# A fourth Strassen quad in every second feed-forward chunk, and the chunk loop written out

## What was changed

Odd chunks take four k pairs as quads instead of three, so that a chunk has 4 quads and 8 plain steps (24 places) where an even one has 3 quads and 10 plain steps (22 places). The order of the steps stands in two strings: G is a plain gate step, U a plain up step, S a quad, and the digit is the k pair. The even order is that of before. The loops over pairs of chunks are replaced by chunks written out, on all engines. The combination and the SiLU get places of their own for each kind of chunk. The sums of activations are made for four k pairs, the fourth in tiles of its own (`s3h`, `s3l`).

```diff
-QUAD_AT = (3, 9, 14)
-CHUNK = CHUNK_RAW + QUADS * (QUAD_PARTS - 2)
-GATE_STEPS = {0: 3, 1: 4, 2: 5, 7: 6, 8: 7}
-UP_STEPS = {13: 3, 18: 4, 19: 5, 20: 6, 21: 7}
+FORMS = QUADS + 1
+FFN_ORDER = ("G3 G4 G5 S0 G6 G7 S1 U3 S2 U4 U5 U6 U7", "G4 G5 S0 G6 S1 G7 U4 S2 U5 S3 U6 U7")
+for c in range(NFC):
+    CHUNK_AT.append(len(FFN))
+    for name in FFN_ORDER[c % 2].split():
...
-UNITS_AT, P1_AT, COMBINED, SILU_AT = 2, 17, 18, 21
+UNITS_AT = 2
+P1_AT, COMBINED, SILU_AT = (18, 20), (19, 21), (21, 23)
...
-            chunk(0)
-            with pe.Fori(0, (NFC - 1) // PAIR) as i:
-                for c in range(1, PAIR + 1):
-                    chunk(c, i * PAIR)
+            for c in range(NFC):
+                chunk(c)
...
-            nc.scalar.activation(ahi[:, 0:KS * QUADS:KS, P:2 * P], asum[:, 0], ACT.Copy)
-            nc.scalar.activation(sfh[:].rearrange("p f n m -> p (f n m)"),
-                                 asum[:, 1:QUAD_PARTS].rearrange("p f n m -> p (f n m)"), ACT.Copy).then_inc(s_hi, 1)
+            nc.scalar.activation(ahi[:, 0:KS * QUADS:KS, P:2 * P], asum[:, 0, 0:QUADS], ACT.Copy)
+            nc.scalar.activation(sfh[:], asum[:, 1:QUAD_PARTS, 0:QUADS], ACT.Copy)
+            nc.scalar.activation(s3h[:], asum[:, :, QUADS], ACT.Copy).then_inc(s_hi, 1)
...
-                dve.wait_ge(unit_hi, U_H3 + QUADS)
+                dve.wait_ge(unit_hi, U_H3 + FORMS)
...
+                vec.tensor_tensor(s3l[:], asum[:, :, QUADS], s3h[:].bitcast(f32), ALU.subtract).then_inc(s_lo, 1)
...
+            for c in range(NFC):
+                for p in range(CHUNK_AT[c + 1] - CHUNK_AT[c]):
...
+                    chunk_split(CHUNK_AT[c] + p + LEAD)
...
+                    if c > 0 and p == 0:
+                        up(c - 1)
+                    if p == COMBINED[c % 2]:
+                        combine(c)
```

More of the change, by code:

```diff
@@ L61 @@
 QUADS = 3
+FORMS = QUADS + 1
 QUAD_PARTS = 4
-QUAD_AT = (3, 9, 14)
 CHUNK_RAW = 2 * SPG
-CHUNK = CHUNK_RAW + QUADS * (QUAD_PARTS - 2)
-GATE_STEPS = {0: 3, 1: 4, 2: 5, 7: 6, 8: 7}
-UP_STEPS = {13: 3, 18: 4, 19: 5, 20: 6, 21: 7}
-RAW_DONE = (1, 2, 3, None, 6, 8, 9, None, 12, 14, None, 17, 19, 20, 21, 22)
-SUMMED = {3: 3, 7: 6, 10: 9}
-V_DN = J_FF + NFC * CHUNK
+FFN_ORDER = ("G3 G4 G5 S0 G6 G7 S1 U3 S2 U4 U5 U6 U7", "G4 G5 S0 G6 S1 G7 U4 S2 U5 S3 U6 U7")
+FFN = []
+FFN_TILES = []
+CHUNK_AT = []
+LAST_QUAD_AT = []
+for c in range(NFC):
+    CHUNK_AT.append(len(FFN))
+    for name in FFN_ORDER[c % 2].split():
+        kind, s = name[0], int(name[1:])
+        if kind == "S":
+            q = len([1 for place in FFN if place[4] == 0])
+            last_quad = len(FFN)
+            FFN += [(len(FFN_TILES), kind, s, q, part) for part in range(QUAD_PARTS)]
+            FFN_TILES += [(c, 0, s), (c, 1, s)]
+        else:
+            FFN.append((len(FFN_TILES), kind, s, None, None))
+            FFN_TILES.append((c, "GU".index(kind), s))
+    LAST_QUAD_AT.append(last_quad)
+CHUNK_AT.append(len(FFN))
+FFN_SUMS = 3 * len([1 for place in FFN if place[4] == 0])
+V_DN = J_FF + len(FFN)
 DOWN_QUADS = 8
@@ L102 @@
 GAINS_AT = {PAIR_AT[1] + 2: 0, PAIR_AT[1] + 3: 1, GROUP_END[2] + 3: 2}
-UNITS_AT, P1_AT, COMBINED, SILU_AT = 2, 17, 18, 21
-PAIR = 2
-DOWN_SUMS = 3 * QUADS * NFC
+UNITS_AT = 2
+P1_AT, COMBINED, SILU_AT = (18, 20), (19, 21), (21, 23)
+DOWN_SUMS = FFN_SUMS
 C_MIX, C_XATTN, C_MEM, C_FFN = 0, KD, 2 * KD, 3 * KD
@@ L261, in build @@
         fat = [shared]
+        fourth_at = [fat[0] + 4 * (FF // P - 2 * KS) * SEQ]
+        s3h = sb("s3h", [P, QUAD_PARTS, P], f32r, at=fourth_at)
+        s3l = sb("s3l", [P, QUAD_PARTS, P], f32r, at=fourth_at)
         fhi = sb("fhi", [P, FF // P, SEQ], f32r, at=fat)
+        assert fourth_at[0] <= fat[0]
         flo = sb("flo", [P, FF // P, SEQ], f32r, at=fat)
@@ L268, in build @@
         sfl = sb("sfl", [P, 3, QUADS, P], f32r, at=fat)
-        form_at = [fat[0] - 2 * 3 * QUADS * P * 4 - 4 * 3 * TT * GC]
-        araw = sb("araw", [P, QUADS, KS, TT, P], at=form_at)
-        asum = sb("asum", [P, QUAD_PARTS, QUADS, P], at=form_at)
+        form_at = [fat[0] - 2 * 3 * QUADS * P * 4 - 4 * (3 * TT * GC + 2 * KS * SEQ)]
+        araw = sb("araw", [P, FORMS, KS, TT, P], at=form_at)
+        asum = sb("asum", [P, QUAD_PARTS, FORMS, P], at=form_at)
         assert form_at[0] <= fat[0] - 2 * 3 * QUADS * P * 4
@@ L354, in unit_bank @@
             return 6 if u % 2 == 0 else 7 if u < U_FF - 1 else 1
[L356 to L364, removed]
         @block.sync
@@ L385, in _ @@
                     sp.dma_start(tile_pair(raw, s), stream[i * RING + s]).then_inc(w_loaded[s], 16)
[L386 to L393, removed]
+            for j in range(RING):
+                sp.wait_ge(lo_ready, J_FF + j - RING + 1)
+                sp.dma_start(tile_pair(raw, j), stream[J_FF + j]).then_inc(w_loaded[j], 16)
+            for i, (r, kind, s, q, part) in enumerate(FFN):
+                if part == 1:
+                    sp.wait_ge(w_sums, 3 * q + 3)
+                elif part == 2:
+                    r += 1
+                    sp.wait_ge(lo_ready, J_FF + i + 1)
+                elif part is None:
+                    sp.wait_ge(lo_ready, J_FF + i + 1)
+                else:
+                    continue
+                j = J_FF + r + RING
+                if j < J_DN:
+                    sp.dma_start(tile_pair(raw, j), stream[j]).then_inc(w_loaded[j % RING], 16)
             for j in range(RING):
@@ L737, in quad_weights, with quad_part @@
                 return ([b[:, v % RING, half * GC:(half + 1) * GC] for b in (whi, wlo)] for half in range(2))
-            def quad_part(c, ci, n, part):
-                v = J_FF + c * CHUNK + QUAD_AT[n] + part
-                opens, closes = n == 0, n == QUADS - 1
+            def quad_part(c, i):
+                v, (r, kind, n, q, part) = J_FF + i, FFN[i]
+                opens, closes = n == 0, i - part == LAST_QUAD_AT[c]
                 left, right = quad_weights(v)
@@ L748, in s_form @@
                 def s_form(f):
+                    if n == QUADS:
+                        return [b[:, f, :] for b in (s3h, s3l)]
                     if f == 0:
@@ L751, in s_form @@
                     return [b[:, f - 1, n, :] for b in (sfh, sfl)]
-                pe.wait_ge(lo_ready, ci * CHUNK + (v + 1))
+                pe.wait_ge(lo_ready, v + 1)
                 if part == 0:
@@ L765, in quad_part @@
                     if opens:
-                        pe.wait_ge(unit_lo, ci * 2 + (U_FF + 2 * c - 1))
+                        pe.wait_ge(unit_lo, U_FF + 2 * c - 1)
                     product(6, s_form(2), left, opens, closes)
@@ L769, in quad_part, with chunk @@
                 done.then_inc(step_used, 1)
[L771 to L783, removed]
+            def chunk(c):
+                for i in range(CHUNK_AT[c], CHUNK_AT[c + 1]):
+                    p, (r, kind, s, q, part) = i - CHUNK_AT[c], FFN[i]
                     if c == 0 and p == 1:
@@ L789, in chunk @@
                     if c > 0 and p == UNITS_AT:
[L790 to L794, removed]
+                        ffn_unit(2 * (c - 1))
+                        ffn_unit(2 * (c - 1) + 1)
+                    if kind == "G":
                         if p == 0:
-                            bank_free(G_FF + 2 * c, ci)
+                            bank_free(G_FF + 2 * c)
@@ L797, in chunk @@
                         if c == 0:
                             pe.wait_ge(unit_lo, U_H3 + s + 1)
[L799 to L806, removed]
@@ L808, in ffn_unit @@
-            def ffn_unit(n, ci):
-                await_out(pe, G_FF + 1 + 2 * (n // 2), ci)
-                pe.wait_ge(unit_lo, ci * 2 + (U_FF + n - 1))
+                        step(J_FF + i, 0, KS * s, ahi, alo, G_FF % 2, p == 0, False)
+                    if kind == "S":
+                        if part == 0 and s == 0:
+                            bank_free(G_FF + 2 * c + 1)
+                            if c == 0:
+                                pe.wait_ge(s_lo, 1)
+                                pe.wait_ge(unit_lo, U_FF - 2)
+                        quad_part(c, i)
@@ L812, in ffn_unit @@
+                    if kind == "U":
+                        opens = "U" not in [place[1] for place in FFN[CHUNK_AT[c]:i]]
+                        if opens:
+                            pe.wait_ge(unit_lo, U_FF + 2 * c)
+                        step(J_FF + i, 0, KS * s, ahi, alo, (G_FF + 1) % 2, (False, opens), s == SPG - 1)
+            def ffn_unit(n):
+                await_out(pe, G_FF + 1 + 2 * (n // 2))
+                pe.wait_ge(unit_lo, U_FF + n - 1)
                 unit(U_FF + n, fact, KS * (n % 2))
-            chunk(0)
@@ L859, in _ @@
                 if i == LEAD:
-                    ffn_unit(2 * (NFC - 1), 0)
-                    ffn_unit(2 * (NFC - 1) + 1, 0)
+                    ffn_unit(2 * (NFC - 1))
+                    ffn_unit(2 * (NFC - 1) + 1)
                 if i == FIRST_QUAD[0]:
@@ L901, in unit @@
                 else:
```

(138 more changed lines are left out.)

## What the kernel has to compute

```python
def swiglu(h, w_gate, w_up, w_down):
    return (jax.nn.silu(h @ w_gate) * (h @ w_up)) @ w_down
...
h = rms_norm(x, g_ffn[l])                 # 256 x 2048
x = x + swiglu(h, w_gate[l], w_up[l], w_down[l])   # 2048 -> 5632 -> 2048
return rms_norm(x, g_final)
```

## Where the time went without the edit

| | before |
|---|---|
| median of three runs | 1198.25 us (1197.28 to 1198.63) |
| the profiled execution | 1197.7 us |
| its span in the profile | 1196.0 us |
| PE (TensorE) busy | 1184.9 us, 99% |
| DVE (VectorE) busy | 930.3 us, 78% |
| ACT (ScalarE) busy | 673.6 us, 56% |
| granted TensorE clock | 0.998 |

### Its profile

How to read it: one execution, slowest core, us unless ns; L and a number is a source line. 1 busy time by engine, 2 the same in 40 slices (tenths; PEclk the granted TensorE clock), 3 DMA queues, 4 the chain that set the end, 5 groups by cost and what they waited for, 6 DMA issues and landing times.

```text
span 1196.0 us, 16405 instructions
## 1 busy us (share of the span) xinstructions
PE 1184.9 (99%) x5421; PEld 982.6 (82%) x5421; DVE 930.3 (78%) x1171; ACT 673.6 (56%) x881; POOL 83.6 (7%) x89
## 2 busy tenths in 40 slices
PE   9999999999999999999999999999999999999997
PEld 7888888888888888888888888888888888888885
DVE  5755555557855666999899899989989889978886
ACT  5665555445744575756556555655555554545553
POOL 0042332200210000000000000000000000000000
PEclk9999999999999999999999999999999999999999
DMA  9865455556556544466666566566655666665663
GB/s 340 296 211 173 162 175 177 174 176 222 166 187 185 191 158 141 159 212 186 202 197 205 176 210 225 166 202 198 209 187 199 213 211 203 211 216 174 200 206 141
DMA packets 65851, 234.52 MB, mean 196 GB/s; under 512 B 7696, under 2 KB 8464, under 8 KB 65424
## 3 DMA queue, kind: packets, MB, share of 16 engines
q1 hardware_dynamic: 63072, 225.60, 57.6%
q10 hardware_dynamic: 2736, 8.35, 1.8%
HBM read 231.83 MB, written 2.10 MB: 196 GB/s over the span
## 4 chain that ended last, share of the span: by engine, by line
PE 93%; DVE 4%; DMA 1%; ACT 1%; issue 1%; SPq 0%; POOLq 0%; POOL 0%; ACTq 0%; DVEq 0%
PE ps L489 24%; PE ps L491 24%; PE ps L490 24%; PE ps L732 6%; PE ps L734 6%; PE ps L733 6%; DVE wlo L1624 2%; PE ps L521 1%; DMA raw<-w_stream 1%; DVE alo L1282 0%; PE ps L604 0%; DVE wlo L1270 0%; PE ps L559 0%; PE ps L564 0%; PE ps L688 0%
## 5 line engine op out<-in xcount | busy, mean ns | idle before, releaser
L1145 ACT ACTIVATE whi<-raw 128x1024 fp32r<-128x1024 f32 (+1 forms) x309 | 303.5, 992 | 216.6 <-PE ps L491 91.5
L1624 DVE TENSOR_TENSOR wlo<-raw,whi 128x1024 fp32r<-128x1024 f32 (+1 forms) x309 | 345.5, 1137 | 25.1 <-ACT whi L1145 24.3
L1270 DVE TENSOR_TENSOR wlo<-raw,whi 128x1024 fp32r<-128x1024 f32 x160 | 198.4, 1245 | 110.9 <-ACT whi L893 110.7
L489 PE MATMUL ps<-whi,ahi 128*128 128x512 f32 x600 | 235.6, 393 | 0.0
L491 PE MATMUL ps<-whi,alo 128*128 128x512 f32 x600 | 233.7, 390 | 0.0
L490 PE MATMUL ps<-wlo,ahi 128*128 128x512 f32 x600 | 233.5, 389 | 0.0
L893 ACT ACTIVATE whi<-raw 128x1024 fp32r<-128x1024 f32 x160 | 168.4, 1058 | 106.9 <-PE ps L491 94.0
L489 PE MATMUL ps<-whi,bhi 128*128 128x512 f32 x448 | 180.0, 402 | 1.5 <-DVE blo L1363 1.0
L491 PE MATMUL ps<-whi,blo 128*128 128x512 f32 x448 | 175.1, 391 | 0.0
L490 PE MATMUL ps<-wlo,bhi 128*128 128x512 f32 x448 | 174.5, 389 | 0.0
L491 PEld LDWEIGHTS ps<-whi,alo 128*128 128x128 f32 x600 | 112.6, 188 | 23.7
(11 more groups left out here) (244 smaller groups left out, 1488.1 us busy)
## 6 DMA issues: line engine op xcount, KB each, us to landing
raw<-w_stream SPq DMA_DIRECT2D x422, 512.0 KB, 4.1
res<-x_in ACTq DMA_DIRECT2D x4, 512.0 KB, 7.9
stage<-mem_in ACTq DMA_DIRECT2D x4, 512.0 KB, 6.1
proj<-mem_T ACTq DMA_DIRECT2D x2, 1024.0 KB, 7.8
stage<-x_T SPq DMA_DIRECT2D x7, 256.0 KB, 7.5
y_out<-res SPq DMA_DIRECT2D x4, 320.0 KB, 3.0
raw<-w_stream SPq DMA_DIRECT2D x4, 256.0 KB, 4.8
gfin<-g_final ACTq DMA_DIRECT2D x1, 1024.0 KB, 4.8
```

The lines of the kernel that those rows point to most:

```text
L489: nc.tensor.matmul(bank, lhsT=a_h, rhs=w_h, start=start, stop=False)
L1145: nc.scalar.activation(whi_here, src, ACT.Copy).then_inc(hi_ready, 1)
L1270: vec.tensor_tensor(tile_pair(wlo, j), tile_pair(raw, j), tile_pair(whi, j).bitcast(f32), ALU.subtract).then_inc(lo_ready, 1)
L1624: vec.tensor_tensor(lo_here, src, hi_here.bitcast(f32), ALU.subtract).then_inc(lo_ready, 1)
```

## On the chip

New time over old: 1.0054, so slower.

The changed kernel takes 1204.23 us (median; 1203.70 to 1205.35) against 1198.25 us before: the ratio on record is 1.0054, 95% interval 1.0039 to 1.0069 (the two medians alone give 1.0050). It is 6.0 us slower, although 15 matmuls are gone. The profiled execution took 1205.26 us, about 1 us over the median, with a span of 1202.9 us (before: 1196.0). In all five runs the time is 2.3 to 2.5 us longer than the span, and before it was 1.6 to 1.7 us longer, so about 0.7 of the 6.0 us lie outside of the span; what they are is not shown.

The account below looks back on a forecast made before the run. The prediction took TensorE to bound the feed-forward stage: 3.3 us saved by fewer matmuls, less 0.7 us for waiting and the start, took 1198.25 us to a forecast of 1195.6 us, range 1193.8 to 1199.0.

Parts of the forecast that it names:

- The gain: Feed-forward chunks: a quad needs 21 matmuls where two plain steps need 24; 15 fewer at 0.222 us save 3.3 us.
- VectorE's added work: Odd chunks: a fourth quad occupies VectorE 6.5 us, replacing plain splits of 2.3 us, so each gains 4.2 us.
- the 1.5 us come out of the lead of the four-slot ring: Odd chunks: VectorE needs 43.2 us, TensorE 41.7; VectorE's lead covers this, and the even chunk behind, 3.4 us free, restores it.
- 0.1 us of waiting per odd chunk: Odd chunks: allowance for TensorE waiting, part of the 0.7 us set against the 3.3 us saved.
- the matmuls ahead of TensorE at the end of the chunk: End of odd chunks: combination and one split take 4.9 us; 24 matmuls, 5.3 us, lie ahead of TensorE, which just fits.
- Writing the chunks out I count as nothing: Replacing chunk loops by written-out chunks was to cost nothing, since TensorE shows no gap at loop ends.
- The start: Start of the feed-forward stage: 0.2 us allowed once for the larger forms of activations.
- The strongest other way: Odd chunks' closely packed quads: VectorE falls behind, each chunk pair loses 1.2 us, ending near 1201 us; no separate chance given.

## Afterwards

### Why the prediction was wrong

It forecast 1195.6 us, 2.65 us faster; the kernel became 6.0 us slower, outside of the range and on the other side.

**The gain was right.** Three matmuls less were to save 0.67 us in each odd chunk. Where the quads do not stall (with less to load or to add up in them), an odd chunk takes 41.75 us against 42.41 before, 0.66 us less, 3.3 us in five.

**VectorE's added work was right too.** It was put at 4.2 us per fourth quad; a pair of chunks has 81.1 us of VectorE work after (40.20 + 40.89) and 76.9 before, 4.2 us more. Only its base was 0.5 us too high: 39.0 us of work per chunk were assumed, 38.4 and 38.5 us are read between the transposes that mark two chunks before.

**The step that failed: "the 1.5 us come out of the lead of the four-slot ring", with 0.1 us of waiting per odd chunk.** By it VectorE, with more work in an odd chunk than TensorE leaves time for, would use up its lead and get it back in the even chunk behind. A quad takes two weight tiles at once, so it needs two of the four slots that the weights are loaded into. The prediction treated the ring of these slots as a store of finished work that only VectorE's speed fills. But a slot is filled again only after VectorE has made the sums and splits of the quad that holds it, a load of 512 KB has landed (4.2 us median) and ScalarE has rounded it. Between the second and the third quad of an odd chunk stand two plain steps, between the third and the fourth only one; VectorE finishes these and then waits, 2.01 and 0.46 us in one odd chunk, while the load is on its way. With 40.45 us of work and 2.7 us of idle time it needs 43.16 us for this chunk, and in the chain of waits nothing but VectorE, loads and ScalarE sets the pace there. That time is missing later for TensorE, at the third parts of the third and the fourth quad (0.33 and 0.47 us in this chunk) and at the first step of the next chunk. An odd chunk took 42.6 to 43.3 us instead of 41.75, a loss of 1.2 us on average where 0.1 us was allowed. **VectorE's added work together with its waits for the slots' loads is the main cause of the measured outcome.** It costs the five odd chunks 5.9 us: the whole gain of 3.3 us and 2.6 more. With the tiles of two quads per odd chunk loaded in an eighth of their size, everything else kept, the chunk stage fell from 427.2 to 422.3 us and the kernel from 1204.23 to 1198.09; with the sums of the fourth quad narrowed to a sixteenth and the loads as they were, to 422.0 us and 1198.91. Either relief takes away 5.3 to 6.1 us of the kernel's time, so neither the work nor the loads alone are the limit. The prediction's sum did count VectorE's work and the matmuls ahead of TensorE at the end of the chunk; it did not count a load at all.

In "Perfetto Trace Analysis", section "Optimization Strategy", the Trainium skill says that the same gap repeating on the engine that should be saturated can mean too few buffers for the next tile. The trace agrees: TensorE's gap at the third part of the fourth quad comes back in every odd chunk, 0.24 to 0.48 us beyond the usual pitch, and a load whose slot was free too late stands in the chain ahead of the one from 795 us. No run added a slot.

**"Writing the chunks out I count as nothing" held for the chunks and failed behind them.** With the chunk loop written out and three quads in every chunk, as before, the chunks took 42.37 and 42.41 us as before. But the list from which SyncE works ends with four waits that have no load behind them, and they held the first load of the down stage until the last split of the chunks: 953.41 us instead of 944.55. The down stage took 237.1 us instead of 234.2. With those waits skipped it took 234.3, and the written-out kernel with three quads fell from 1202.84 to 1199.32 us. Beside the fourth quads, this is the second cause, 2.8 us by the trace; with the fourth quads in place the median fell by only 0.6 us, from 1204.23 to 1203.66, and the rest of that difference is not explained. In the changed kernel itself the size of this cause is therefore not shown by the times.

**The start was mis-sized:** 0.2 us were allowed for making the sums of activations for four k pairs instead of three. The first transposes of the stage came 0.9 us later in the profile (538.68 instead of 537.81), but counted from the same matmul ahead of the stage they came 1.5 us later (222.11 instead of 220.62), and by the same 1.5 us in the kernels with three quads, which make the same four sums. That these sums are the reason is read from the trace; no run leaves only them out.

By the profiles the costs are 6.5 us of stalls in the chunks (5.9 in the odd ones, 0.6 in the even ones), 2.9 in the down stage and 1.5 at the start, where 0.7 us were allowed in all; the gain is 3.3 us.

**The strongest other way was named, but too small and with half of its reason.** It had VectorE falling behind in the closely packed quads by 1.2 us per pair of chunks, near 1201 us. The loss per odd chunk came out about that large (42.9 against 41.75 on average), but only because waits for loads came to the work; and the two other costs came on top. VectorE was in fact 97% busy in an odd chunk that lost nothing (40.34 of 41.75 us, with short loads).

That VectorE combines the quad products of even chunks one place later than before is no cost: put back, it made the kernel 6 us slower, 1210.22 us.

### What to carry to other kernels

Count a ring of slots by the whole loop that a slot goes through (last use, load, preparation), not by the busy time of the engine that fills it: where a step holds two of four slots, the next such step can wait for a load of 4.2 us, which shows nowhere in a list of busy shares. Add that wait to the engine's work before comparing it with the time that is left. Where a loop is written out, look at what the issuing engine passes in order at the seams: a wait with nothing behind it still holds what follows. And read the loss of TensorE from the starts of a repeated mark, not from the list of its waits.

### What the runs showed of the hardware

- A 512 KB load landed in 4.2 us (median), a 64 KB one of the same queue in 1.9 us: an eighth of the bytes, 45% of the time. "DMA: Bandwidth & Descriptors" of the Trainium skill gives, in the section "Anatomy of one DMA — SWDGE (gpsimd) path", about 2 us of fixed time per DMA for another issuing path. SyncE's queue comes near that here: a straight line through the two medians puts its fixed part at 1.6 us, an estimate.
- After a wait, the first matmul of a quad part is shown with 0.50 us instead of 0.39, and its successor started 0.33 us behind it instead of 0.23 (823.82 to 824.15 us): each stall in these chunks costs about 0.1 us more than the wait.
- Between the first and the last marks TensorE's listed waits sum to 1.2 us, while this stretch is 6.5 us over its time without stalls (427.2 us against 424.0 less five times 0.66): a gap between starts is listed as idle only as far as it is longer than a matmul's shown 0.39 us, and what is left is not listed where it is short (0.09 us at 832.36).
